# One ring of four slots for raw weights and their two halves

### What is the reference?

```python
m  = adaln(c, w_ada, b_ada);  mc = adaln(c_ctx, w_ada, b_ada)      # six modulations of 2048
p  = modulate(x, sh1, sc1) @ w_in                                   # also for ctx with mc
# p -> qd kd vd (differential attention, 8 heads), qh zf zb ih gh (two gated scans, 8 heads)
o_da = rms_norm(diff_attend(rope(qd), rope(kd) + keys of ctx, vals, lam))
o_hg = rms_norm(scan(qh, zf, ih) + flip(scan(flip(qh), flip(zb), flip(ih)))) * silu(gh)
y  = concat(o_da, o_hg) @ w_out
h  = layer_norm(ALPHA * x + gt1 * y)
ff = square(relu(modulate(h, sh2, sc2) @ w_ff1)) @ w_ff2
out = layer_norm(ALPHA * h + gt2 * ff)
```

### What does the change do?

The four ring slots take the place of two raw buffers and three slots. A chunk is loaded into the low half of its own slot, ScalarE writes the high half, VectorE subtracts in place. So a load waits until the slot's last chunk is used (`free_at`), and a chunk is split three steps ahead (`ahead`) where it was two. SyncE's load stands behind the modulation loads of its step. In the rounds three slots are for values, one holds Y, and Y's halves are made ahead of the chain work of the round; TensorE gathers first as well. Later the ring has six slots where it had five, and two raw buffers fewer.

```diff
-RING_A, RING_B = 3, 5
+RING_A, RING_U, RING_V, RING_B = 3, 4, 3, 6
-INTER_STEP = 3
-LEVEL_STEP = 5
+INTER_STEP = 2
+LEVEL_STEP = 4
...
+    wraw = [nc.alloc_sbuf_tensor_at(f"wraw{i}", [P, CW], f32, offset=ring_place + 8 * CW * i + 4 * CW) for i in range(RING_U)]
...
-    rawb += raw
...
     def free_at(n):
+        if n < U0:
+            return n - RING_A + 1
+        if n < V0 + RING_V:
+            return n - RING_U + 1
+        if n < OUT0:
+            return n - RING_V + 1
...
     def ahead(n):
         if n < V0:
-            return min(n + RING_A - 1, V0 - 1)
+            return min(n + RING_U - 1 if n + RING_U - 1 >= U0 else n + RING_A - 1, V0 - 1)
...
+            def ring_load(n):
+                sp.wait_ge(S["chunk_used"], free_at(n))
                 load(n)
...
             for n in range(STARTED, A_CHUNKS):
-                for m in splits(n):
-                    if EARLY + IN_PLACE + RAW_A <= m + RAW_A < A_CHUNKS:
-                        sp.wait_ge(S["lo_ready"], m + 1)
-                        load(m + RAW_A)
                 kind, h, c = ORDER[n]
                 if kind == "own":
                     if ada_own(h, c):
                         ada_next()
-                    continue
-                for e in slots_of(h, c):
-                    for _ in range(ada_turns(h, e)):
-                        ada_next()
+                else:
+                    for e in slots_of(h, c):
+                        for _ in range(ada_turns(h, e)):
+                            ada_next()
+                if U0 < n + RING_U < V0 + 2:
+                    ring_load(n + RING_U)
...
-                values_load(m + 2)
+                ring_load(V0 + m + 3)
...
             for m in range(VALUES):          # TensorE
+                gathered(m)
                 if m == INTER_STEP + 1:
                     inter_weights(HEADS - 1)
...
-                gathered(m)
                 if m > 0:
                     valued(m - 1)
...
                 split_hi(V0 + m)             # ScalarE
                 if m + 1 < KT:
                     slab_high(m + 1)
+                if m == DA_STEP:
+                    values_taken(0)
+                gathered_high(m)
                 if m == 0:
+                    gate_chain(last, 1)
                     run_exp(last, 0)
-                    gate_chain(last, 1)
...
                 split_lo(V0 + m)             # VectorE
                 if m + 1 < KT:
                     slab_low(m + 1)
+                if m + 2 < KT:
+                    slab_modulate(m + 2)
+                if m == DA_STEP:
+                    values_taken(0)
+                if m in ADA_STEPS:
+                    ada_sum()
+                gathered_low(m)
```

More of the change, by code:

```diff
@@ L93 @@
 IN_PLACE = len(FIRST) - EARLY
+U0 = EARLY + IN_PLACE
 V0 = A_CHUNKS
@@ L202, in build @@
     dmat = sb("dmat", [P, OWN])
-    raw = [sb(f"raw{i}", [P, CW]) for i in range(RAW_A)]
-    w2 = [sb(f"w2_{i}", [P, 2, CW], f32r) for i in range(RING_A)]
+    ring_place = cur[0]
+    w2 = [sb(f"w2_{i}", [P, 2, CW], f32r) for i in range(RING_U)]
+    wraw = [nc.alloc_sbuf_tensor_at(f"wraw{i}", [P, CW], f32, offset=ring_place + 8 * CW * i + 4 * CW) for i in range(RING_U)]
+    raw = [nc.alloc_sbuf_tensor_at(f"raw{i}", [P, CW], f32, offset=ring_place + 8 * CW * (RING_U - 1) + 4 * CW * i) for i in range(RAW_A)]
     x_place = cur[0]
@@ L281, in build @@
     dah = nc.alloc_sbuf_tensor_at("dah", [P, NT_TILES, HO], f32r, offset=x_place)
-    y2 = [w2[RING_A - 1][:, b, :].rearrange("p (h v n) -> p h v n", h=HEADS, v=2) for b in range(2)]
     cur[0] = x_place
@@ L315, in build @@
     cur[0] = start_place
-    w2 += [sb(f"w2_{i}", [P, 2, CW], f32r) for i in range(RING_A, RING_B)]
+    w2 += [sb(f"w2_{i}", [P, 2, CW], f32r) for i in range(RING_U, RING_B)]
     assert cur[0] <= chain_end
@@ L374, in build @@
     raw_loaded = [nc.alloc_semaphore(f"raw_loaded{i}") for i in range(RAW_A + IN_PLACE)]
+    wraw_loaded = [nc.alloc_semaphore(f"wraw_loaded{i}") for i in range(RING_U)]
     rawb_loaded = [nc.alloc_semaphore(f"rawb_loaded{i}") for i in range(RAW_B)]
@@ L389, in raw_of @@
             return place[:, (n - EARLY) % 2 * CW:(n - EARLY) % 2 * CW + CW], raw_loaded[RAW_A + n - EARLY], 16
+        if n < EARLY:
+            return raw[n % RAW_A], raw_loaded[n % RAW_A], 16 * (n // RAW_A + 1)
         if n < OUT0:
-            m = n if n < EARLY else n - IN_PLACE
-            return raw[m % RAW_A], raw_loaded[m % RAW_A], 16 * (m // RAW_A + 1)
+            slot = slot_of(n)
+            return wraw[slot], wraw_loaded[slot], 16 * sum(slot_of(p) == slot for p in range(U0, n + 1))
         slot = (n - OUT0) % RAW_B
@@ L413, in slot_of @@
     def slot_of(n):
+        if n < U0:
+            return ring_at(n) % RING_A
         if n < V0:
-            return ring_at(n) % RING_A
-        return (n - V0) % 2 if n < OUT0 else (n - OUT0) % RING_B
+            turn = (n - U0) % RING_U
+            return RING_U - 1 if turn == 0 else ring_at(U0 - RING_U + turn) % RING_A
+        if n < OUT0:
+            return slot_of(V0 - RING_U + (n - V0) % RING_V)
+        turn = (n - OUT0) % RING_B
+        return slot_of(OUT0 - RING_V + turn) if turn < RING_V else Y_SLOT if turn == RING_V else turn
+    Y_SLOT = slot_of(V0 - 1)
+    assert sorted(slot_of(OUT0 + j) for j in range(RING_B)) == list(range(RING_B))
+    y2 = [w2[Y_SLOT][:, b, :].rearrange("p (h v n) -> p h v n", h=HEADS, v=2) for b in range(2)]
     def free_at(n):
-        if n < V0:
+        if n < U0:
             return n - RING_A + 1
+        if n < V0 + RING_V:
+            return n - RING_U + 1
         if n < OUT0:
-            return max(p for p in range(n) if slot_of(p) == slot_of(n)) + 1
+            return n - RING_V + 1
         if n < OUT0 + RING_B:
-            return OUT0 - 1 if slot_of(n) == 0 else OUT0
+            return min(n - RING_V + 1, OUT0)
         return n - RING_B + 1
@@ L446, in source @@
         return wstream[BIG_CHUNKS + n - A_CHUNKS]
-    assert V0 % RAW_A == IN_PLACE % RAW_A == EARLY % RAW_A == 0
     small_numbers = {small_chunk(0, i) for i in range(SMALL)}
@@ L541, in _ @@
                 sp.dma_start(adar[t % 4][:, :, :], wada_early[t]).then_inc(S[f"ada0_loaded{t % 4}"], 16)
[L542 to L547, removed]
+            for n in range(EARLY, U0):
+                sp.wait_ge(S["ada0_lo"], HALVES - 6 + 2 * ((n - EARLY) // 2))
+                load(n)
+            sp.wait_ge(S["lo_ready"], EARLY)
+            load(U0)
+            def ring_load(n):
+                sp.wait_ge(S["chunk_used"], free_at(n))
                 load(n)
@@ L574, in _ @@
                         ada_next()
-                    continue
-                for e in slots_of(h, c):
-                    for _ in range(ada_turns(h, e)):
-                        ada_next()
-            def values_load(i):
-                sp.wait_ge(S["lo_ready"], V0 + i - RAW_A + 1)
-                load(V0 + i)
+                else:
[4 more added lines that the diff above has]
+                    ring_load(n + RING_U)
             def slab_load(m):
@@ L609, in _ @@
             rows_load(1)
-            values_load(0)
             for m in range(4):
                 slab_load(m)
-            values_load(1)
+            rows_load(2)
+            ring_load(V0 + 2)
             for m in range(KT):
[L615 to L620, removed]
+                if m + 3 < KT:
+                    rows_load(m + 3)
+                if m + 4 < KT:
                     slab_load(m + 4)
-                values_load(m + 2)
+                ring_load(V0 + m + 3)
             for m in range(KT):
-                if m + 2 < KT:
-                    values_load(KT + m + 2)
+                if m + 3 < KT:
+                    ring_load(V0 + KT + m + 3)
                 for _ in range(ADA_STEPS[KT + m]):
@@ L632, in _ @@
             for n in range(OUT0 + IN_SLABS + IN_LATE, N_CHUNKS):
-                if n < OUT0 + RAW_B - IN_ADA:
-                    sp.wait_ge(S["lo_ready"], OUT0 - RAW_A + n - OUT0 - IN_SLABS - IN_LATE + 1)
-                elif n < OUT0 + RAW_B:
+                if n < OUT0 + RAW_B:
                     sp.wait_ge(S["ada_summed"], ADA_TURNS)
@@ L1016, in split_hi @@
                     wait_ring(act, ring_at(n))
-                else:
+                elif n < U0 or n >= OUT0:
                     act.wait_ge(S["chunk_used"], free_at(n))
@@ L1225, in _ @@
                     slab_high(m + 1)
+                if m == DA_STEP:
+                    values_taken(0)
+                gathered_high(m)
                 if m == 0:
+                    gate_chain(last, 1)
                     run_exp(last, 0)
-                    gate_chain(last, 1)
-                if m == INTER_STEP:
+                if m == INTER_STEP - 1:
                     run_exp(last, 1)
@@ L1241, in _ @@
                 if m == KT:
-                    act.wait_ge(S["y_full"], KT)
```

(15 more changed lines are left out.)

### What does the profiler show before the change?

One profiled execution on the slowest core, in us unless ns is written; L12 is line 12 of the kernel. 1 busy time (PEld: TensorE's weight loads), 2 busy tenths in 40 slices (PEclk: granted clock), 3 DMA queues, 4 the chain that ended last, 5 costly groups with the idle time before them and its releaser, 6 DMA issues.

```text
span 1372.6 us, 14982 instructions; the slowest of 8 cores (1350.0 to 1372.6 us)
## 1 busy us (share of the span) xinstructions
PE 1135.4 (83%) x5262; PEld 872.7 (64%) x5262; DVE 1029.2 (75%) x1393; ACT 673.9 (49%) x840; POOL 72.3 (5%) x70
## 2 busy tenths in 40 slices
PE   3777889998989898989788997868498898778785
PEld 1222678877878787877677786756365665555453
DVE  4787557676867777775689867569889998778776
ACT  2776443334343434331534442246478787666772
POOL 0322300000000000000015000000100000000000
PEclk8998877879999999999889998879699999989986
DMA  9899555768777777774674589889699999999991
GB/s 281 282 332 337 182 169 168 207 196 226 210 220 231 225 226 222 228 215 141 152 153 141 124 248 292 291 286 308 190 331 330 335 331 334 332 334 329 339 331 63
DMA packets 91753, 338.82 MB, mean 247 GB/s; under 512 B 10512, under 2 KB 10976, under 8 KB 87584
## 3 DMA queue, kind: packets, MB, share of 16 engines
q1 hardware_dynamic: 88560, 329.64, 77.2%
q10 hardware_dynamic: 2720, 6.85, 1.5%
q0 software_dynamic: 400, 1.38, 0.3%
HBM read 337.27 MB, written 0.56 MB: 246 GB/s over the span
## 4 chain that ended last, share of the span: by engine, by line
PE 37%; DVE 26%; DMA 18%; issue 7%; ACT 7%; DVEq 3%; POOL 0%; SPq 0%; ACTq 0%; POOLq 0%
PE acc L742 23%; DVE w L1319 14%; DMA rawb<-wstream 10%; ACT w L1019 4%; PE sc L881 3%; DMA adab<-wada_late 3%; PE acc L941 3%; DMA xst<-xc 2%; DVE adab L1643 2%; PE qb L760 2%; PE tb L799 2%; DMA raw<-wstream 1%; DMA adar<-wada_early 1%; PE acc L896 1%; PE sc L778 1%
## 5 line engine op out<-in xcount | busy, mean ns | idle before, releaser
L742 PE MATMUL acc<-x,w 128*128 128x512 f32 (+1 forms) x1920 | 394.3, 367 | 39.7 <-DVE w L1319 39.0
L742 PEld LDWEIGHTS acc<-x,w 128*128 128x128 f32 x1920 | 329.2, 203 | 91.8 <-ACT w L1019 41.7
L1319 DVE TENSOR_TENSOR w<-rawb,w 128x1024 fp32r<-128x1024 f32 x266 | 312.1, 1220 | 51.0 <-ACT w L1019 49.7
L1019 ACT ACTIVATE w<-rawb 128x1024 fp32r<-128x1024 f32 x266 | 268.9, 1051 | 52.4 <-DMA rawb<-wstream 39.6
L1019 ACT ACTIVATE w<-raw 128x1024 fp32r<-128x1024 f32 (+1 forms) x146 | 151.6, 1050 | 263.7 <-PE acc L742 136.1
L1319 DVE TENSOR_TENSOR w<-raw,w 128x1024 fp32r<-128x1024 f32 (+1 forms) x146 | 176.1, 1214 | 114.5 <-ACT w L1019 114.3
L1643 DVE CUSTOM_DVE_ANT_0 adab<-adab,silrow 128x1024 f32<-128x1024 f32 x128 | 155.8, 1218 | 35.6 <-DMA adab<-wada_late 35.3
L986 PE MATMUL sc<-w,uhl 128*128 128x512 f32 x512 | 149.3, 432 | 25.0 <-DVE uhl L1817 9.9
L941 PE MATMUL acc<-w,fhl 128*128 128x512 f32 x512 | 143.5, 427 | 24.3 <-DVE w L1319 21.4
L986 PEld LDWEIGHTS sc<-w,uhl 128*128 128x128 f32 x512 | 96.8, 204 | 76.3 <-issue 32.7
L941 PEld LDWEIGHTS acc<-w,fhl 128*128 128x128 f32 x512 | 98.6, 203 | 62.8 <-ACT w L1019 27.7
(11 more groups left out here) (238 smaller groups left out, 1095.3 us busy)
## 6 DMA issues: line engine op xcount, KB each, us to landing
rawb<-wstream SPq DMA_DIRECT2D x266, 512.0 KB, 18.2
adab<-wada_late SPq DMA_DIRECT2D x128, 512.0 KB, 5.1
raw<-wstream SPq DMA_DIRECT2D x101, 512.0 KB, 6.1
adar<-wada_early SPq DMA_DIRECT2D x32, 1024.0 KB, 10.1
raw<-wown SPq DMA_DIRECT2D x41, 512.0 KB, 4.9
xst<-xc ACTq DMA_DIRECT2D x16, 384.0 KB, 9.1
xkf<-xt SPq DMA_DIRECT2D x14, 384.0 KB, 6.7
mrow<-rows SPq DMA_DIRECT2D x16, 256.0 KB, 6.2
```

Source lines behind the costliest of these rows:

```text
L742: ins = pe.matmul(bank[:, lo:hi], w2[slot_of(n)][:, w, kk * P:(kk + 1) * P], x2[:, CK * j + kk, lo // OWN:hi // OWN, x, :], start=j == 0 a ...
L1019: act.activation(whi(slot)[:, 0:width(n)], buf[:, 0:width(n)], ACT.Copy).then_inc(S["hi_ready"], 1)
L1319: tt(wlo(slot)[:, 0:w], raw_of(n)[0][:, 0:w], w2[slot].bitcast(f32)[:, 0, 0:w], ALU.subtract).then_inc(S["lo_ready"], 1)
```

### How fast was the old version?

| | |
|---|---|
| median of 3 runs | 1383.98 us |
| profiled execution | 1374.42 us |
| its span on the slowest core | 1372.6 us (eight cores: 1350.0 to 1372.6) |
| TensorE busy | 1135.4 us (83%) |
| VectorE busy | 1029.2 us (75%) |
| ScalarE busy | 673.9 us (49%) |
| DMA, mean over the span | 247 GB/s, 338.82 MB |
| chain that ended last | TensorE 37%, VectorE 26%, DMA 18%, issue 7%, ScalarE 7% |

### Faster or slower?

Run time went up by 23.8%.

The kernel takes 1708.56 us (median of 4, 1706.42 to 1710.64) against 1382.17 us before on the same chip: ratio 1.2383, 95% interval 1.2328 to 1.2438. The profiled execution has a span of 1705.9 us on its slowest core, core 4 as before, where it was 1372.6 us.

The account below looks back on a forecast made before the run. The prediction took a closed loop of load, halves and VectorE's step work to bound the projection stage: 1384 + 326 for the loop - 44 for quicker loads and the rounds = 1666 us; it predicted 1665, 8 times in 10 between 1540 and 1760.

Parts of the forecast that it names:

- That a loop would form, and would set the pace and not TensorE: Projection stage: load, high half, low half, VectorE's step work, next load close a loop; 565 us against 335 for 58 chunks.
- The rival on the other side: Projection stage: TensorE closes the loop, load and halves (7.8 us) fit in 17 us of lead; 1369 us, no own chance given.
- Its price: Projection stage: 4.8 us more per looped step, plus 96 us for some 20 such steps before 320 us; together +326 us.
- quicker loads: Projection stage: fewer transfers at a time may shorten a load by half a us, 68 x 0.5 = 34 us less.
- the turn of the loop: Projection stage: 5.2 us load, 1.06 and 1.22 us halves, some 0.3 us semaphores, 7.8 us in all, plus VectorE's other work.
- 68 looped steps: Projection stage: steps with a modulation sum, 48 of the 58 chunks between 320 and 655 us and some 20 before.
- A gain of 10 us in the rounds and behind: Value rounds and behind: Y halves ahead of the chain work and a sixth slot late may return 10 us.

### Why was the prediction right, and where a step of it missed?

The main cause: in the projection stage the change put each weight load behind SyncE's wait for the last modulation sum of the step and let VectorE split that chunk as the first thing of the next step. This closes a loop (sum, load, high half, low half, the step's work, sum) in which every load stands bare. The kernel before, with nothing changed but this place and lead of the load, took 1708.45 us in its one run, against 1372.29 us without it; the changed kernel took 1708.56 us, against 1382.17 before. With the sums' wait taken out of the loads' queue (GpSimd sends the modulation loads) and the queue order mended in the last 16 rounds, the changed kernel took 1384.02 us, 1.014 of the time before.

Step by step:

- **That a loop would form, and would set the pace and not TensorE: right.** The chain that ended last goes through it piece by piece between 700 and 760 us, ScalarE waits 458 us for transfers in 640 us of the stage, and TensorE is idle for 227 of these 640 us, 189 of them for copies, small matrices and low halves that ScalarE and VectorE make only after they have stood for a load. The rival on the other side, that three chunks of lead would hide the load, is refuted by the same numbers: 9.85 us per chunk (65 chunks in 640 us) against 5.8 before.
- **Its price: right in kind, 20 us short.** Forecast was 326 us more for the stage, less 34 us for quicker loads, so 292; it lost 312 us. The quicker loads came as thought (medians of 4.7 and 4.6 us to landing against 5.9 and 5.2). Too small was the turn of the loop. From the end of a sum to the end of the low half the forecast allowed 7.3 us (7.8 for load, halves and semaphores, less 0.5). In the chain two turns between 719 and 737 us take 8.2 and 7.3 us, and in 54 turns on core 4 between 320 and 960 us in which the weight load goes right behind a modulation load the mean is 7.8 us. Part of it is SyncE's issue of the modulation load, which stands between the sum and the weight load: with the gaps around it 0.4 us, where 0.3 us were allowed for all semaphores of a turn. Half a us in each of 68 looped steps is some 34 us, an estimate, more than the 20 that were missing; what made up the rest is open.
- **A gain of 10 us in the rounds and behind: wrong.** The first 16 rounds did get 5.7 us shorter; whether Y's halves ahead of the chain work made that was not tried. The last 16 got 24.3 us longer and what follows 2.7. The forecast took the new work order into account and not SyncE's queue in those rounds: there the trap is mirrored, and modulation loads stand behind a ring load that waits for a used chunk. With the two turned round, these rounds took 107.8 us (132.6 without), against 106.5 in the kernel before. The two misses, 20 and 31 us on core 4, lie on the same side; the time came out 44 us above the forecast 1665 us, inside its range.
- **The shared slot itself: nearly free; the forecast's sum had no term for it.** A chunk lands in the low half of its own ring slot, so its load may leave only when the slot's last chunk is used. With the modulation loads on GpSimd and the rounds' order mended, what stays of all parts together is 1.4%, and the projection stage ends 13 to 20 us later on five cores, 6 us later on two and 4 us earlier on one. Which part of this is the slot's and which comes from sending by GpSimd is open.
- **The lower clock came with the loop and went with it.** The granted clock in the stage is 0.71 of full speed in the mean, a mix of its two levels (1.2 and 2.4 GHz), where it was 0.95 and more between 320 and 600 us; matmuls of the stripes take 399 ns in the mean against 367. In this stage TensorE stands idle for microseconds at a time (7.1 us before the twelve small matmuls of one mixing, which then take 2.83 us where they took 1.45 before). With the modulation loads on GpSimd the clock was at 0.94 again with the same matmuls. So it is most likely a result of the loop and not a cause; no run changed the clock alone.

One expectation of an experiment missed as well: putting the load ahead of the modulation loads of its own step was to open the loop, 1400 to 1430 us. It took 1495.65 us. The queue passes on the wait of the step before too (SyncE's weight load goes 0.4 us behind a modulation load that waited for a sum, and ScalarE then stands 4.3 us for it), so the loop now runs over two steps; the kernel before with its load in the late place and four chunks ahead, also a two-step loop, took 1457.29 us and lost 81 us in the stage against 95. Another queue for the waiting loads gave these back.

The Trainium skill, "DMA: Bandwidth & Descriptors", section "Anatomy of one DMA — SWDGE (gpsimd) path", states that "any semaphore wait happens on the issuing sequencer before dispatch". By it a wait for a sum, made by SyncE's sequencer, holds back each load behind it in the program; the traces agree, with 4.7 us from issue to landing but up to 12 us of ScalarE's waiting for one chunk.

The same page says under "Issuing engines are not separate DMA queues" that starting DMAs from several engines saves only the sequencer's time, "usually small relative to the DMA itself". The trace agrees for the issue itself: 0.33 us on SyncE and 0.53 us on GpSimd, and a modulation load landed no quicker from GpSimd (4.8 us, against 3.6 us in the changed kernel). What moving these loads saved was another thing, the time in which weight loads stood behind SyncE's waits for sums: the kernel went from 1.0729 to 1.014 of the time before (1472.24 and 1384.02 us).

### What carries over to other kernels?

When a load moves within an in-order queue, write down what the queue waits for ahead of it, and who must have it next: if the engine whose work releases the wait is the one that needs the load in its next step, the whole latency is paid every step, here even with chunks split three steps ahead of TensorE. Count the lead from the moment the load can be sent, not from the slots that exist. Two streams with different releasers (a sum here, a used chunk there) can hold each other up in one queue, in either order, as both stages showed here; a queue for each removed it in the stage where it was tried.

### What did the runs show that was not expected?

The last 16 rounds lost 24.3 us through the mirrored order of the same two streams. And a loop over two steps still costs 81 to 95 us in the projection stage, 1.2 to 1.4 us for each of 68 looped steps (an estimate), although a load with its halves (7.3 us) is shorter than two of TensorE's chunks (11.6 us). The work of VectorE's steps comes on top of it, and the steps are unequal (one turn of the one-step loop took 9.3 us, the next 12.6); that long steps aren't made up by short ones would explain the cost, but no run shows it.
